# The scan's log decays as pairs of single-pass products, one behind each of four weight units

## The chip, the cores and the metric

The kernel is one program on one core of a Trainium2 chip. The metric is device time in microseconds (us) from start to end of one execution, the median of the runs. One execution was also taken by the hardware profiler; its span and its rows are what is read here.

## The reference

One layer of a streaming encoder on 256 tokens of width 2048, in float32. What the change touches is the Mamba-2 scan of the token-mixing half. Each of 64 heads has a log decay per token, `ad = dt * a`, and needs the matrix of decays between two tokens:

```python
def segsum_exp(a):
    cs = jnp.cumsum(a, axis=-1)
    diff = cs[..., :, None] - cs[..., None, :]
    return jnp.exp(jnp.where(mask, diff, -jnp.inf))
...
decay = segsum_exp(ad)
cb = jnp.einsum('bclgn,bcsgn->bgcls', cc, bc)
y_diag = jnp.einsum('bghcls,bcsghp->bclghp', cb[:, :, None] * decay, xdt)
```

The kernel computes the scan over blocks of 128 tokens instead of 64. `diff[s, l]` is the sum of `ad` over the tokens between s and l. It is made as a matrix product: a strictly triangular matrix of ones (`strict`), times `rad[k, (h, l)] = upper[k, l] * ad[k, h]`, where `upper` is a triangular matrix of ones.

## The kernel before

**Units.** Every weight matrix goes through TensorE in units of 128 x 2048 float32 values. SyncE loads a unit into one of four buffers (`raw`). ScalarE copies it, rounded to the single-pass format float32r, into `whi` (helper `hi`, L1089). VectorE subtracts to get the rest, `wlo` (helper `lo`, L1520). TensorE then runs three float32r products for each piece: high by high, low by high, high by low (`channel_unit`, L686 to L688, 48 matmuls of 256 columns; `token_unit`, L666 to L668, 24 matmuls of 512 columns). There are two buffers for `whi` and `wlo`, so `hi` of unit n+2 waits until TensorE has done unit n (`pe_used`), and TensorE waits for `lo` of the unit that it starts (`lo_ready`).

**The scan's stage (`ssd_pair`).** Eight groups of heads, numbered `grp`, with 10 units each: q = 0 to 3 make x of the group, two (k = 0, 1) make B and C, four make z. They are called units 0 to 9 of the group here. Units 10 and up are the first of the next group. Each engine has one fixed order of instructions, written out by hand; they meet at semaphores only.

- *Log decays.* GpSimd writes `rad` for 4 heads of one block (L2212, 128 x 512, one of two buffers), four times for a group. TensorE multiplies it by `strict` in full float32 into banks 3 and 2 of `aux` in turn (L895). ScalarE takes the exponential into `mt` (L1279). Products 0 and 1 are behind unit 2 (after `turn_y`, the transposes L947 of the group before), products 2 and 3 behind unit 3. `diff_done` starts at 2, so that GpSimd may write `rad` 0 and 1 of a group as soon as the buffers are free.
- *Modulation (`ada2`).* The second modulation's matrix is multiplied on VectorE while the stage runs: in four steps for a group, each of two loads of 512 KB that GpSimd issues (L2184) and four multiply-adds of 128 x 512 (L1567, L1569). GpSimd may issue the loads of step 1 only when VectorE has used those of step 0 (`ada3_used`). In GpSimd's order the loads of step 1 stand ahead of `rad` 2.
- *VectorE's order in a group:* step 0, `lo` of unit 4, step 1, `lo` of unit 5, the convolution of x (L1833, L1840; it reads units 0 to 3 from PSUM), `lo` 6, the convolution of B, `lo` 7, that of C, `lo` 8, `lo` 9, `mt` times C.B (L1865), step 2, `lo` 10, step 3, `lo` 11, y from its parts (L1875 to L1881), `lo` 12, y times the gate (L1885, `yg_ready`), `lo` 13, the modulation's row (L1677), the reciprocal of the norm (L1537), y times it (L1890, `ytok_ready`, for which `turn_y` waits).

`strict` and `upper` are parts of the tile of constants `con`, so that the profile names both `con`.

Of the kernel before, what the change touches and what calls it, by code (L numbers as in the profile page):

```python
# [8 lines left out]
F32 = mybir.dt.float32  # L9
F32R = mybir.dt.float32r  # L10
# [124 lines left out]
def build(nc, a, out, stop="all"):  # L135
    ctx = ExitStack()
    with ctx:
# [14 lines left out]
        def sem(name):  # L152
            return ctx.enter_context(nc.semaphore(name))
# [11 lines left out]
        toend = sm("toend", [P, HEADS])  # L165
        fromst = sm("fromst", [P, HEADS])
        cos2 = sm("cos2", [P, BLK, ROPE])
        sin2 = sm("sin2", [P, BLK, ROPE])
# [85 lines left out]
        yg = at("yg", 178 * KB, [P, BLK, W])  # L254
        rad = at("rad", 182 * KB, [P, 2, 4, P])
        mt = at("mt", 186 * KB, [P, BLK, HG, P])
# [154 lines left out]
        neg_a = sem("neg_a")  # L411
        adt_ready = sem("adt_ready")
        cum_ready = sem("cum_ready")
        decay_ready = sem("decay_ready")
# [232 lines left out]
        def _(pe):  # L647
# [48 lines left out]
            pe.sem_inc(pe_used, 2)  # L696
            pe.sem_inc(diff_done, 2)
            pe.sem_inc(acc_summed, 2)
# [184 lines left out]
            if on("ssd"):  # L883
                def ssd_pair(i, first):
                    for g in range(2):
                        u, bx, bb = 10 * g, 1 - g, g
                        grp = i * 2 + g

                        def log_decays(ks):

                            for k in ks:
                                pe.wait_ge(rad_ready, grp * 4 + (k + 1))
                                if k >= 2:
                                    pe.wait_ge(decay_exp, grp * 4 + (k - 1))
                                mm(aux[:, 3 - k % 2, :], strict, rad[:, k % 2, :, :].rearrange("p h l -> p (h l)"),  # L895
                                   start=True, stop=True).then_inc(diff_done, 1)

                        for q in range(4):
                            channel_unit(U_SSD, u + q, i, N_SSD, h_hi, h_lo, 4 * q, DC - 1, slab_tiles(bx))
                            if q == 0 and grp:  # L900

                                sum_slab(aux[:, 2, :], 1 - g, grp - 1 + ADA_SSD)
                            if q == 2:

                                pe.wait_ge(row_ready, grp + (ADA_SSD + 1))
                                if not (first and g == 0):
                                    turn_y(grp)
                                log_decays((0, 1))
                            if q == 3:
                                log_decays((2, 3))  # L910
                        for k in range(2):
                            channel_unit(U_SSD, u + 4 + k, i, N_SSD, h_hi, h_lo, 0, DC - 1,
                                         [(ps[:, bb, k, 0:SEQ], 0, True)], kcs=DC)
                        zout = [ps[:, bx, b, :] for b in range(BLK)]
                        token_unit(U_SSD, u + 6, i, N_SSD, h_hi, h_lo, 0, DC - 1, zout)
# [165 lines left out]
        def _(act):  # L1081
# [164 lines left out]
            if on("mla"):  # L1246
                act.wait_ge(o_read, 4)
                for q in range(4):
                    F(oT_hi[:, 4 * q:4 * q + 4, :], oT[:, 4 * q:4 * q + 4, :], ACT.Copy).then_inc(o_hi_ready, 1)
                act.wait_ge(cum_ready, 1)  # L1250
                F(toend[:, :], aux[:, 2, 0:HEADS], ACT.Exp)
# [18 lines left out]
            if on("ssd"):  # L1270
                def ssd_pair(i, first):
                    for g in range(2):
# [3 lines left out]
                        def decays(ks):  # L1276
                            for k in ks:
                                act.wait_ge(diff_done, grp * 4 + (k + 3))
                                F(mt[:, k // 2, 4 * (k % 2):4 * (k % 2) + 4, :].rearrange("p h l -> p (h l)"),  # L1279
                                  aux[:, 3 - k % 2, :], ACT.Exp).then_inc(decay_exp, 1)  # L1280
# [11 lines left out]
                        hi(U_SSD, u + 5, i, N_SSD)  # L1292
                        decays((2, 3))
                        hi(U_SSD, u + 6, i, N_SSD)
                        for t in range(4):
                            act.wait_ge(conv_done, grp * 6 + (t + 1))
                            F(xc[:, t, :], xc[:, t, :], ACT.Silu).then_inc(silu_done, 1)
# [213 lines left out]
        def _(dve):  # L1511
# [281 lines left out]
            if on("mla"):  # L1793
                for q in range(4):
                    dve.wait_ge(o_hi_ready, q + 1)
                    V.tensor_tensor(oT_lo[:, 4 * q:4 * q + 4, :], oT[:, 4 * q:4 * q + 4, :],
                                    oT_hi[:, 4 * q:4 * q + 4, :].bitcast(F32), ALU.subtract).then_inc(o_split, 1)

                dve.wait_ge(b_free, 5)
                for s in range(4):  # L1800
# [369 lines left out]
        def _(pool):  # L2170
# [23 lines left out]
            if on("ssd"):  # L2194

                pool.wait_ge(ada2_used, 4 + 8 * ADA_SSD)
                pool.wait_ge(decay_ready, 1)
                pool.wait_ge(params_in, 16 * 17)

                pool.wait_ge(pe_used, U_SSD + 2)  # L2200
                with pool.Fori(0, 4) as i:
                    S.enter(i, 4)
                    for g in range(2):
# [4 lines left out]
                        for k in range(4):  # L2208
                            if k == 2:
                                ada2(grp + ADA_SSD, 1, True)  # L2210
                            pool.wait_ge(diff_done, grp * 4 + (k + 1))
                            G.tensor_tensor(rad[:, k % 2, :, :], upper.unsqueeze(1).broadcast_to([P, 4, P]),  # L2212
                                            adt[:, k // 2, ds(hd + 4 * (k % 2), 4)].unsqueeze(2).broadcast_to([P, 4, P]),
                                            ALU.mult).then_inc(rad_ready, 1)
# [137 lines left out]
```

## Time and profile before

| | |
|---|---|
| median of 3 runs | 2778.26 us (2775.3 to 2779.2) |
| profiled execution | 2779.95 us, its span 2778.2 us |
| TensorE, matmul busy | 2365.2 us, 85% |
| VectorE busy | 2085.8 us, 75% |
| ScalarE busy | 1000.6 us, 36% |
| GpSimd busy | 864.8 us, 31% |
| the scan's stage | about 508 to 1066 us from the span's start |

PE is TensorE, PEld its weight loads, DVE VectorE, ACT ScalarE, POOL GpSimd, SP SyncE. "L895" is line 895 of the kernel before. A matmul in full float32 shows as two records. The duration that a matmul's record shows holds the way through the array; how often one follows another is read from the distance between their starts, or from the chain of waits. In brackets behind a row stands how long its engine sat idle ahead of it, and on whom it waited. "busy" in a group of rows is the sum over its instructions.

### The profile page before, as it was taken

The numbers are of one execution on the slowest core, as the hardware profiler recorded it, in microseconds if no ns is written. First come the engines' busy times: TensorE is split into PE (matmuls) and PEld (weight loads), VectorE is DVE, ScalarE is ACT, GpSimd is POOL, SyncE is SP. The second block draws the span as 40 slices with busy tenths as digits, with TensorE's granted clock in tenths as the row PEclk, the third lists the DMA queues.
The fourth block names the chain that finished last, engine by engine and source line by source line (L and its number), as shares of the span: only waits on it lengthen the run. The fifth ranks groups of instructions, "written<-read, shape, count | busy, mean of one in ns | idle before, by whom it ended". The sixth has DMA issues, their size and how long they took to land.

```text
span 2778.2 us, 37954 instructions
## 1 busy us (share of the span) xinstructions
PE 2365.2 (85%) x14324; PEld 1985.2 (71%) x14324; DVE 2085.8 (75%) x2545; ACT 1000.6 (36%) x1420; POOL 864.8 (31%) x725
## 2 busy tenths in 40 slices
PE   3789999999999999999969876676666679999990
PEld 3679989888888889999859766665566654444440
DVE  7767769778888886445575899999999786665579
ACT  1144453344444444433343222226777650000000
POOL 0000001122222221000000466665666524444343
PEclk9789999999999999999989888887777799999995
DMA  8746669766666665555645899999999959999996
GB/s 337 325 170 217 226 218 326 248 216 215 212 212 212 212 212 182 183 182 181 236 182 196 307 411 417 419 414 397 410 404 402 375 189 414 414 413 415 414 413 246
DMA packets 143722, 817.87 MB, mean 294 GB/s; under 512 B 16552, under 2 KB 19232, under 8 KB 69328
## 3 DMA queue, kind: packets, MB, share of 16 engines
q0 software_dynamic: 93200, 477.21, 43.9%
q1 hardware_dynamic: 48480, 335.95, 32.6%
q10 hardware_dynamic: 1888, 2.59, 0.3%
q8 instruction: 105, 1.72, 0.2%
q14 instruction: 49, 0.40, 0.0%
HBM read 811.46 MB, written 4.23 MB: 294 GB/s over the span
## 4 chain that ended last, share of the span: by engine, by line
PE 44%; DVE 26%; DMA 18%; issue 6%; ACT 3%; POOL 1%; ACTq 0%; DVEq 0%; POOLq 0%
DMA vrow<-in_p_vg,acc 12%; DVE rrow L2082 10%; PE ps L686 9%; PE ps L688 9%; PE ps L687 9%; DMA rrow<-in_peer_u,acc 4%; PE ps L666 3%; PE ps L668 3%; PE ps L667 3%; DVE ps L2109 3%; DVE wlo L1520 1%; DMA ada_in<-in_p_ada 1%; DVE oh L2121 1%; PE aux L938 1%; ACT whi L1089 1%
## 5 line engine op out<-in xcount | busy, mean ns | idle before, releaser
L1520 DVE TENSOR_TENSOR wlo<-raw,whi 128x2048 fp32r<-128x2048 f32 x216 | 496.9, 2302 | 336.2 <-ACT whi L1089 327.3
L1089 ACT ACTIVATE whi<-raw 128x2048 fp32r<-128x2048 f32 x216 | 412.2, 1911 | 698.1 <-PE ps L688 521.3
L2261 POOL DMA_INDIRECT rrow<-in_peer_u,acc x252 | 412.1, 1635 | 249.4 <-DVE dots L2082 121.2
L686 PE MATMUL ps<-h_hi,whi 128*128 128x256 f32 x1552 | 451.8, 291 | 1.7 <-DVE wlo L1520 1.4
L2082 DVE CUSTOM_DVE_ANT_0 rrow<-rrow,h 128x2048 f32<-128x2048 f32 x197 | 439.9, 2287 | 15.4 <-DMA rrow<-in_peer_u,acc 14.7
L2109 DVE SCALAR_TENSOR_TENSOR ps<-vrow,acc,ps 128x1024 f32<-128x1024 f32 x254 | 327.1, 1288 | 163.5 <-DMA vrow<-in_p_vg,acc 149.2
L687 PE MATMUL ps<-h_lo,whi 128*128 128x256 f32 x1552 | 439.4, 283 | 0.0
L688 PE MATMUL ps<-h_hi,wlo 128*128 128x256 f32 x1552 | 439.4, 283 | 0.0
L2261 POOL DMA_INDIRECT vrow<-in_p_vg,acc x256 | 245.6, 959 | 317.8 <-DVE ps L2109 226.7
L686 PEld LDWEIGHTS ps<-h_hi,whi 128*128 128x128 f32 x1552 | 298.2, 192 | 17.1 <-issue 8.9
L687 PEld LDWEIGHTS ps<-h_lo,whi 128*128 128x128 f32 x1552 | 298.2, 192 | 5.8 <-issue 5.7
L688 PEld LDWEIGHTS ps<-h_hi,wlo 128*128 128x128 f32 x1552 | 297.9, 192 | 0.0
L2184 POOL DMA_DIRECT2D ada_in<-in_p_ada x128 | 69.3, 542 | 700.0 <-DVEq L1671 547.2
L1029 PE MATMUL aux<-hT,rT 128*128 128x128 f32 x1792 | 239.0, 298 | 37.6 <-ACT rT L1414 37.6
L1029 PEld LDWEIGHTS aux<-hT,rT 128*128 128x128 f32 x1792 | 233.0, 214 | 45.8 <-issue 33.3
L1074 PE MATMUL aux<-vden,wt 128*128 128x512 f32 x512 | 241.1, 593 | 0.0
L1019 PE MATMUL ps<-con,rrow 128*128 128x128 f32 x880 | 155.9, 352 | 73.2 <-DMA rrow<-in_peer_u,acc 73.1
L1569 DVE SCALAR_TENSOR_TENSOR acc<-ada_in,csil,acc 128x512 f32<-128x512 f32 x240 | 186.0, 775 | 38.0 <-DMA ada_in<-in_p_ada 26.2
L1019 PEld LDWEIGHTS ps<-con,rrow 128*128 128x128 f32 x880 | 142.6, 187 | 79.8 <-DMA rrow<-in_peer_u,acc 79.8
L1104 ACT ACTIVATE st<-st,con 128x2 f32<-128x2 f32 (+1 forms) x18 | 5.2, 294 | 508.7 <-DVE st L1547 508.5
L1414 ACT ACTIVATE rT<-ps 128x1024 f32<-128x1024 f32 x112 | 111.3, 1022 | 210.9 <-PE ps L1019 208.0
L1074 PEld LDWEIGHTS aux<-vden,wt 128*128 128x128 f32 x512 | 97.7, 191 | 123.3 <-issue 123.3
(340 smaller groups left out, 4446.0 us busy)
## 6 DMA issues: line engine op xcount, KB each, us to landing
raw<-in_p_in SPq DMA_DIRECT2D x104, 1024.0 KB, 4.8
ada_in<-in_p_ada POOLq DMA_DIRECT2D x128, 512.0 KB, 5.1
vden<-in_p_vd SPq DMA_DIRECT2D x64, 1024.0 KB, 8.1
ada_in<-in_p_ada SPq DMA_DIRECT2D x32, 1024.0 KB, 9.7
raw<-in_p_so SPq DMA_DIRECT2D x32, 1024.0 KB, 4.7
raw<-in_p_mo SPq DMA_DIRECT2D x16, 1024.0 KB, 6.8
raw<-in_p_bc SPq DMA_DIRECT2D x16, 1024.0 KB, 7.0
raw<-in_p_mix SPq DMA_DIRECT2D x16, 1024.0 KB, 4.8
```

What stands on the lines that cost most here:

```text
L686: mm(o, wh, x_hi[:, k, :], start=(k == 0 and first), stop=False, skip_group_check=True)
L687: mm(o, wh, x_lo[:, k, :], start=False, stop=False, skip_group_check=True)
L688: last = mm(o, wl, x_hi[:, k, :], start=False, stop=(k == klast), skip_group_check=True)
L1019: last = nc.tensor.transpose(ps[:, half, t // 4, (t % 4) * P:(t % 4) * P + P], row_tile(r)[:, c:c + P], ident)
L1029: last = mm(aux[:, 3, j * P:j * P + P], rT[:, kc, :], hT[b][:, kc, :], start=(kc == 0), stop=(kc == DC - 1), skip_group_check=True)
L1074: last = mm(aux[:, 2 * b + n, :], wt_column(b, 2 * u + q), vden[:, u % 4, q, n * W:n * W + W], start=(u == 0 and q == 0), stop=(u == NVU - ...
L1089: F(whi[:, n % 2, :, 0:cols_], raw[:, n % 4, :, 0:cols_], ACT.Copy).then_inc(hi_ready, 1)
L1520: V.tensor_tensor(wlo[:, n % 2, :, 0:cols_], raw[:, n % 4, :, 0:cols_], whi[:, n % 2, :, 0:cols_].bitcast(F32), ALU.subtract).then_inc(lo_ ...
L1569: last = V.scalar_tensor_tensor(acc_, tile[:, kc, :], csil[:, k:k + 1], acc_, ALU.mult, ALU.add)
L2082: last = V.tensor_tensor_reduce(row, row, h2[:, b, :], 1.0, 0.0, ALU.mult, ALU.add, dots[:, k, e:e + 1])
L2109: last = V.scalar_tensor_tensor(o, row, w, o, ALU.mult, ALU.add)
L2261: return G.indirect_dma_start(out=dst, out_offset=None, in_=table, in_offset=bass.IndirectOffsetOnAxis(ap=eid_all[:, r:r + 1], axis=0))
```

## The change

The log decays `adt` are split once into a float32r part and its rest (`adt_parts`, ScalarE and VectorE, ahead of the stage in which the attention's output is projected), and GpSimd makes a float32r copy of `strict` once. Each of the four `rad` of a group is now 128 x 1024, both parts at once, in one buffer instead of two, so one instruction of GpSimd writes twice as much and must wait until the product before has been read. Each product is two float32r matmuls that add up in PSUM instead of one in float32. The products stand one each behind units 1, 2, 3 and 4; the first waits for `yg_ready` of the group before. `diff_done` starts at 1.

```diff
+        adt_parts = at("adt_parts", small[0], [P, 2, BLK, HEADS], F32R)
-        rad = at("rad", 182 * KB, [P, 2, 4, P])
+        rad = at("rad", 182 * KB, [P, 2, 4, P], F32R)
+        strict_r = at("strict_r", 195 * KB + 512, [P, P], F32R)
+        adt_hi_ready, sines_before = sines_ready, 4
+        adt_split, angles_before = angles_ready, 1
-            pe.sem_inc(diff_done, 2)
+            pe.sem_inc(diff_done, 1)
-                        def log_decays(ks):
-                            for k in ks:
-                                pe.wait_ge(rad_ready, grp * 4 + (k + 1))
-                                if k >= 2:
-                                    pe.wait_ge(decay_exp, grp * 4 + (k - 1))
-                                mm(aux[:, 3 - k % 2, :], strict, rad[:, k % 2, :, :].rearrange("p h l -> p (h l)"),
-                                   start=True, stop=True).then_inc(diff_done, 1)
+                        def log_decay(k):
+                            pe.wait_ge(rad_ready, grp * 4 + (k + 1))
+                            if k >= 2:
+                                pe.wait_ge(decay_exp, grp * 4 + (k - 1))
+                            for e in range(2):
+                                last = mm(aux[:, 3 - k % 2, :], strict_r[:, :],
+                                          rad[:, e, :, :].rearrange("p h l -> p (h l)"), start=(e == 0), stop=(e == 1))
+                            last.then_inc(diff_done, 1)
...
+                            if q == 1:
+                                if not (first and g == 0):
+                                    pe.wait_ge(yg_ready, grp)
+                                log_decay(0)
                             if q == 2:
                                 pe.wait_ge(row_ready, grp + (ADA_SSD + 1))
                                 if not (first and g == 0):
                                     turn_y(grp)
-                                log_decays((0, 1))
+                                log_decay(1)
                             if q == 3:
-                                log_decays((2, 3))
+                                log_decay(2)
                         for k in range(2):
                             channel_unit(U_SSD, u + 4 + k, i, N_SSD, h_hi, h_lo, 0, DC - 1,
                                          [(ps[:, bb, k, 0:SEQ], 0, True)], kcs=DC)
+                            if k == 0:
+                                log_decay(3)
...
+                F(adt_parts[:, 0], adt[:, :, :], ACT.Copy).then_inc(adt_hi_ready, 1)
...
-                                act.wait_ge(diff_done, grp * 4 + (k + 3))
+                                act.wait_ge(diff_done, grp * 4 + (k + 2))
...
-                        decays((2, 3))
+                        decays((2,))
                         hi(U_SSD, u + 6, i, N_SSD)
+                        decays((3,))
...
+                dve.wait_ge(adt_hi_ready, sines_before + 1)
+                V.tensor_tensor(adt_parts[:, 1], adt[:, :, :], adt_parts[:, 0].bitcast(F32), ALU.subtract)\
+                    .then_inc(adt_split, 1)
...
+                pool.wait_ge(adt_split, angles_before + 1)
+                S.step(G.tensor_copy(strict_r[:, :], strict))
+                S.wait()
...
                             pool.wait_ge(diff_done, grp * 4 + (k + 1))
-                            G.tensor_tensor(rad[:, k % 2, :, :], upper.unsqueeze(1).broadcast_to([P, 4, P]),
-                                            adt[:, k // 2, ds(hd + 4 * (k % 2), 4)].unsqueeze(2).broadcast_to([P, 4, P]),
+                            per_row = adt_parts[:, :, k // 2, ds(hd + 4 * (k % 2), 4)].bitcast(F32)
+                            G.tensor_tensor(rad[:, :, :, :],
+                                            upper.unsqueeze(1).unsqueeze(1).broadcast_to([P, 2, 4, P]),
+                                            per_row.unsqueeze(3).broadcast_to([P, 2, 4, P]),
                                             ALU.mult).then_inc(rad_ready, 1)
```

## Rows read from the trace of the kernel before

**Rows 1.** The page: TensorE's busy time, and its granted clock in 40 slices.
```profile
PE 2365.2 (85%) x14324; PEld 1985.2 (71%) x14324; DVE 2085.8 (75%) x2545; ACT 1000.6 (36%) x1420; POOL 864.8 (31%) x725
PEclk9789999999999999999989888887777799999995
```
**Rows 2.** Windows: stretch, its us, busy PE, PEld, DVE, ACT, POOL, clock, DMA.
```profile
505.00:1095.00 590.00, 582.60 (x3891) 520.50 (x3890) 464.26 (x533) 269.64 (x275) 156.08 (x136) 1.00 0.61 211
657.30:685.70 28.40, 27.64 (x210) 25.35 (x208) 23.94 (x33) 18.18 (x25) 5.86 (x6) 1.00 0.64 223
```
**Rows 3.** Groups of instructions and waits, 505 to 1095 us: busy, mean; wait, times, longest.
```profile
L895 PE MATMUL aux<-rad,con 128*128 128x512 f32 x64 | 30.1, 592 | 0.0
L2212 POOL TENSOR_TENSOR rad<-con,adt 128x512 f32<-128x512 f32 x32 | 51.1, 1614 | 0.6
PE aux L947 <- DVE yg L1890: 4.5, 8, 0.6
```
**Rows 4.** The chain of waits, 495 to 720 us: start, us, what.
```profile
534.75 1.72 PE aux L895 x4
...
657.52 1.92 ACT whi L1089
...
667.23 5.68 DMA ada_in<-in_p_ada
...
685.74 0.50 PE ps L666
...
691.28 0.23 PE ps L668
```
**Rows 5.** VectorE in order of time, one group: start, us, what, [idle ahead].
```profile
656.05 1.22 DVE L1885 TENSOR_TENSOR yg<-yg,zs 128x1024 f32<-128x1024 f32 x1
659.47 2.29 DVE L1520 TENSOR_TENSOR wlo<-raw,whi 128x2048 fp32r<-128x2048 f32 x1 [2.20 <-ACT whi L1089]
661.68 0.67 DVE L1677 TENSOR_TENSOR adarow<-aux,adarow 1x512 f32<-1x512 f32 x1
...
666.75 2.29 DVE L1520 TENSOR_TENSOR wlo<-raw,whi 128x2048 fp32r<-128x2048 f32 x1 [0.23 <-DVE acc L1569]
669.44 2.50 DVE L1569 SCALAR_TENSOR_TENSOR acc<-ada_in,csil,acc 128x512 f32<-128x512 f32 x2 [0.40 <-DMA ada_in<-in_p_ada]
672.93 1.54 DVE L1569 SCALAR_TENSOR_TENSOR acc<-ada_in,csil,acc 128x512 f32<-128x512 f32 x2 [1.00 <-DMA ada_in<-in_p_ada]
...
683.40 2.28 DVE L1520 TENSOR_TENSOR wlo<-raw,whi 128x2048 fp32r<-128x2048 f32 x1
```
**Rows 6.** GpSimd and VectorE in order of time, narrow windows within 667 to 672 us.
```profile
667.77 2.16 POOL L2212 TENSOR_TENSOR rad<-con,adt 128x512 f32<-128x512 f32 x1
...
669.44 1.05 DVE L1569 SCALAR_TENSOR_TENSOR acc<-ada_in,csil,acc 128x512 f32<-128x512 f32 x1 [0.40 <-DMA ada_in<-in_p_ada]
...
669.91 1.48 POOL L2212 TENSOR_TENSOR rad<-con,adt 128x512 f32<-128x512 f32 x1
...
670.52 1.42 DVE L1569 SCALAR_TENSOR_TENSOR acc<-ada_in,csil,acc 128x512 f32<-128x512 f32 x1
```
**Rows 7.** Durations by line, 505 to 1095 us: ns min/median/max.
```profile
L2212 POOL TENSOR_TENSOR rad<-con,adt x32: 1030/1479/2510, 509.3 to 1014.4; 128x512 f32<-128x512 f32 x32
...
L1880 DVE TENSOR_TENSOR yg<-yg,x_tok x8: 693/1091/1607, 582.9 to 1065.4; 128x512 f32<-128x512 f32 x8
...
L1879 DVE TENSOR_TENSOR yg<-yg,aux x8: 686/689/690, 582.1 to 1064.7; 128x512 f32<-128x512 f32 x8
```
**Rows 8.** VectorE in order of time, the group where step 1 comes soonest.
```profile
873.48 2.29 DVE L1520 TENSOR_TENSOR wlo<-raw,whi 128x2048 fp32r<-128x2048 f32 x1 [0.23 <-DVE acc L1569]
876.36 2.30 DVE L1569 SCALAR_TENSOR_TENSOR acc<-ada_in,csil,acc 128x512 f32<-128x512 f32 x2 [0.59 <-DMA ada_in<-in_p_ada]
878.98 1.54 DVE L1569 SCALAR_TENSOR_TENSOR acc<-ada_in,csil,acc 128x512 f32<-128x512 f32 x2 [0.32 <-DMA ada_in<-in_p_ada]
```
**Rows 9.** VectorE in order of time, behind the place where `adt_parts` is now split.
```profile
417.33 2.29 DVE L1520 TENSOR_TENSOR wlo<-raw,whi 128x2048 fp32r<-128x2048 f32 x1 [4.00 <-ACT whi L1089]
```

## The prediction, made before the change was run

> **What bounds the kernel now.** The page first: matmuls fill 85% of the span and more of its middle, and the clock row shows 9 tenths and more through slices 9 to 24, where the scan's stage lies [rows 1]. The windows next: from 505 to 1095 us TensorE is busy 582.60 of 590.00 us at a granted clock of 1.00, the level of 2.4 GHz [rows 2]. Read alone, this says that any matmul time taken away is won. The chain of waits and VectorE's own order say something else, and they decide here.
>
> I take one group of heads, the one whose x, B and C are made from 644 to 692 us. Let T0 = 657.52 us be the moment when ScalarE may copy unit 13's weights (unit 3 of this group), since TensorE has just done this group's unit 1 [rows 4]. All four log decay products lie between T0 and the start of this group's unit 6, at 685.74 [rows 4]. Two paths run there.
>
> *TensorE's path:* it is busy 27.64 of 28.40 us [rows 2], 3.44 of them in the four products (1.72 for two, four records [rows 4]); 0.6 us more it waits for the normalised y (4.5 us in 8 waits [rows 3]).
>
> *VectorE's path:* `lo` 13 starts at 659.47 behind ScalarE's copy, the row step at 661.68, `lo` 4 at 666.75 behind step 0 of the modulation, the two halves of step 1 at 669.44 and 672.93, both behind a transfer (idle 0.40 and 1.00), and after `lo` 5 and the convolution `lo` 6 runs from 683.40 to 685.68 [rows 5]. TensorE starts unit 6 0.06 us later and shows a wait there [rows 4]. So VectorE's path takes 28.16 us from T0 and ends last. Nothing on it waits for a log decay product: its transfer of 5.68 us [rows 4] depends on VectorE's own step 0. In the other groups I place the two ends within about 0.3 us of each other.
>
> **What the change takes away.** A float32 product costs 0.86 us (1.72 / 2 [rows 4]). A float32r matmul of 512 columns goes by in 0.23 (L668 [rows 4]), so a pair costs 0.46. Won: 0.40 x 32 = 12.8 us of TensorE's work. L895 has 30.1 us of records [rows 3], but these hold the way through the array. The product behind unit 1 also fills most of the 0.6 us wait for y. So TensorE is ready for unit 6 some 2 us earlier, and waits there: `lo` 6 ends when VectorE's path lets it. What is won is at most TensorE's lead over that path before: nothing in the group read here, about 0.1 us in every second group by my estimate, 0.4 us in all. Behind unit 6 no instruction is removed.
>
> **What it adds.** GpSimd's `rad` was 128 x 512, 1.03 us where nothing disturbs it [rows 7]. 128 x 1024 I take at twice that, 2.06 us. The page has no `rad` written in float32r, nor with four dimensions; bounds: 1.03 (the width is free), and 2 x 2.51 = 5.0 (the slowest one [rows 7], doubled). I take 2.06, since the quick ones are those of an undisturbed start.
>
> What counts is when these writes run. GpSimd and VectorE disturb each other. `rad` beside `lo` 4 took 2.16 us, 1.27 of them before `lo` 4 ended; a multiply-add of step 1 took 1.05 and then 1.42 us beside `rad` (two undisturbed ones take 1.54 [rows 5]), and the `rad` between them 1.48 [rows 6]. The y sum that reads two tiles from SBUF goes from 0.69 to 1.61 us, the one that reads PSUM and SBUF stays at 0.69 [rows 7]. The starts fit a turn-taking: whoever comes second waits for the whole instruction of the other, less some 0.2 us of its own start.
>
> The Trainium skill says this in "SBUF — State Buffer", section "SBUF: two separate sides": a VectorE op with two SBUF inputs and a GpSimd op that reads SBUF take the shared ports as an exclusive lock for a whole instruction. By that rule, the trace agrees; a fair split of bandwidth would make each term below about half as large, some 5 us in all.
>
> - *`rad` 0:* before, 0 and 1 ran in one go beside y's sums; now one of the same length. Nothing. The first product now waits for `yg_ready`; that multiply ends at 657.27 [rows 5], just when unit 1 ends. A tenth late costs TensorE's spare time only.
> - *`rad` 1:* may start only when product 0 has been read. T0 - 0.1 + 0.46 for the pair + some 0.4 for the array, two semaphores (estimate: 0.2 + 0.2): 658.1 to 660.1. `lo` 13 comes at 659.47 and waits 0.65 - 0.2, some 0.4 us. It lies on the path: behind it the row step, at 661.68, and the reciprocal [rows 5]. 7 groups x 0.4 = 3 us. Bounds 0 and 0.7 each.
> - *`rad` 2:* behind step 1's second load (issued by 667.7) it waits for `lo` 4 until 669.04 [rows 5] and ends by 671.1. The first half of step 1 is held 0.4 us longer than before; this is covered by the 1.00 us for which the second half waits for its load. TensorE, done with unit 3 by about 671, hardly waits.
> - *`rad` 3:* before, it ran ahead of 671.39 [rows 6] and cost nothing that counts. Now: `rad` 2's end at 671.0, product 2 and the same 0.9 us, start at 671.9, end at 673.9. The second half of step 1 comes at 672.93 and is held 1.0 - 0.2 = 0.8 us. Its distance from `lo` 4's end is 3.89 us here and 3.21 in the closest group (878.98 - 875.77 [rows 8]), where the wait would be 1.5. Mean about 0.9 x 8 = 7 us. Bounds: 0, and 2.0 each if held for a whole write, 16 us.
> - *Product 3* is behind unit 4, 6 us after `rad` 3 started: no wait. Step 2's loads are issued some 3 us later than before, and used 30 us later.
> - *Once:* the split of `adt` lies ahead of a `lo` for which VectorE idles 4.00 us [rows 9]; the copy of `strict` lies in the stage's first 14 us, before product 0. Nothing; without cover under 1 us together.
>
> Sum: 3 + 7 - 0.4 = +9.6 us. The profiled execution took 2779.95 us, 1.7 above the median of 2778.26. From it 2789.6, against the median 2787.9; I say 2788.
>
> **Rivals.**
> - *A, the forecast:* VectorE's path is as long as before plus what `rad` 1 and 3 hold up. 2788.
> - *B, no hold-up counts:* the VectorE path stands, but the writes fall between its two-input instructions, or 128 x 1024 is quicker than twice. For: both windows are narrow, 0.6 to 1 us. Against: step 1's second half comes 2 us behind `rad` 2 at most. -0.4 to +5: 2778 to 2783.
> - *C, the other side, faster:* TensorE has some 2 us to spare ahead of unit 6, and takes what VectorE's path gives back. It gives if step 1's loads land sooner: VectorE idles 0.40 + 1.00 us for them [rows 5]. The load took 5.68 us [rows 4]; from about 5 us down the gain beats the hold-up. At its best 1.4 x 7 = 10 us without any hold-up: 2768. Against: nothing in the change moves a transfer or its issue. If TensorE's 12.8 us were all won, 2765; the 0.50 at unit 6 [rows 4] speaks against it.
> - *D, `rad` much dearer:* at 5 us, `rad` 2 ends at 674, product 2 is 3 us late and `rad` 3 holds TensorE too. Twice 5 us in place of twice 2.06 adds 6 us for TensorE, less its 2 us of lead: +4 for a group, at least 2806. It decides from about 3.2 us for one write.
>
> **How the numbers follow.** A 0.57, B 0.23, C 0.09, D 0.11. The measurement tells 0.2%, 5.6 us, from no change. A from +6 to +16 is slower but for 0.03 of its chance; D is slower; B is within the bound. Faster 0.08, within 0.26, slower 0.66. The range reaches from B's lower end, 2777, to 2800, and leaves out most of C and D.
>
> **What would show it.** In the changed profile: matmul records of 512 columns for the products with 0.23 us between them; TensorE waiting for `lo` at unit 6 in every group, 1.5 to 3 us, where 0.5 stood; `lo` 13 and the second half of step 1 longer by 0.4 and 0.8 us with `rad` beside them; from T0 to `lo` 6's end 29 to 29.8 us instead of 28.16; `rad` at about 2.1 us undisturbed. It is wrong if TensorE does not wait at unit 6 (then its work was the bound), if those two instructions keep their length (B), or if it waits for `rad` ahead of product 2 or 3 by over 1 us (D).

## The result, and the profile after

The kernel after takes **2802.64 us** (median of 4 runs, 2796.66 to 2804.46) against 2777.66 for the kernel before beside it: ratio **1.0088 [1.0075, 1.01]**, about 25 us slower. The forecast was 2788, the range 2777 to 2800. The direction was right, the time was not: 15 of the 25 us have no term in the sum.

The page after, against [rows 1]: engines' busy time, and the granted clock in 40 slices.

```profile
PE 2371.8 (85%) x14324; PEld 1997.0 (71%) x14324; DVE 2090.4 (75%) x2546; ACT 1001.8 (36%) x1421; POOL 886.5 (32%) x726
PEclk9789999999999999999989978877777799999995
```

TensorE did 12.8 us less work by the forecast's count and shows 6.6 us more. The clock row tells nothing by itself: no slice of the scan's stage (slices 8 to 16) shows a digit below 9, since a slice is 70 us wide.

VectorE in order of time, the group of [rows 5]; T0 is 660.41 here. Columns as there.

```profile
662.36 2.66 DVE L1534 TENSOR_TENSOR wlo<-raw,whi 128x2048 fp32r<-128x2048 f32 x1 [3.39 <-ACT whi L1101]
...
669.83 2.29 DVE L1534 TENSOR_TENSOR wlo<-raw,whi 128x2048 fp32r<-128x2048 f32 x1 [0.23 <-DVE acc L1583]
...
672.73 2.48 DVE L1583 SCALAR_TENSOR_TENSOR acc<-ada_in,csil,acc 128x512 f32<-128x512 f32 x2 [0.61 <-DMA ada_in<-in_p_ada]
675.38 2.92 DVE L1583 SCALAR_TENSOR_TENSOR acc<-ada_in,csil,acc 128x512 f32<-128x512 f32 x2 [0.17 <-DMA ada_in<-in_p_ada]
...
687.22 2.28 DVE L1534 TENSOR_TENSOR wlo<-raw,whi 128x2048 fp32r<-128x2048 f32 x1
```

GpSimd in the same stretch, `rad` 1, 2 and 3.

```profile
660.97 1.90 POOL L2235 TENSOR_TENSOR rad<-con,adt_parts 128x1024 fp32r<-128x1024 f32 x1 [7.38 <-PE aux L899]
...
670.85 3.03 POOL L2235 TENSOR_TENSOR rad<-con,adt_parts 128x1024 fp32r<-128x1024 f32 x1
...
674.85 2.12 POOL L2235 TENSOR_TENSOR rad<-con,adt_parts 128x1024 fp32r<-128x1024 f32 x1 [0.97 <-PE aux L899]
```

`lo` 13 takes 2.66 us where 2.29 stood, beside `rad` 1. The second half of step 1 takes 2.92 instead of 1.54, beside `rad` 3. `rad` 2 waited for `lo` 4 and ends at 673.88; product 2 and 0.97 us later `rad` 3 starts. `lo` 6 ends at 689.50, 29.09 us behind T0 instead of 28.16.

TensorE's waits in the whole stage (505 to 1125 us): who waits, for whom, sum, times, longest.

```profile
PE ps L670 <- DVE wlo L1534: 21.4, 8, 2.7
...
PE aux L959 <- DVE yg L1908: 3.0, 8, 0.5
```

So TensorE waits for `lo` 6 in each of the 8 groups, as forecast. What stands behind that wait was not. The chain of waits, start, us, what:

```profile
687.31 2.21 DVE wlo L1534
689.56 0.53 PE ps L670
690.09 0.43 PE ps L671
...
692.65 0.43 PE ps L671
693.08 0.40 PE ps L672
693.47 0.23 PE ps L670
```

and windows around it, with the columns of [rows 2]:

```profile
685.00:690.00 5.00, 2.33 (x18) 2.08 (x18) 4.96 (x8) 3.38 (x5) 0.00 (x0) 0.99 0.09 34
690.00:695.00 5.00, 5.00 (x17) 3.91 (x16) 4.46 (x6) 0.00 (x0) 0.00 (x0) 0.67 0.58 213
695.00:700.00 5.00, 5.00 (x28) 4.22 (x27) 2.18 (x4) 3.37 (x3) 0.05 (x1) 1.00 0.58 211
```

Unit 6's matmuls follow each other at 0.43 us up to the ninth, the rest at 0.23. The granted clock of that window is 0.67, a mixture of its two levels (1.2 and 2.4 GHz), between windows of 0.99 and 1.00. The engine had idled 2.67 us just before. This happens in 8 of 8 groups: from the start of unit 6 to the next group's T0 it is 42.4 us, where before it is 40.8. TensorE is on the path there, so all of the 1.6 us counts.

**The account**, from the two profiled executions. T0 to the end of `lo` 6, summed over 8 groups, is 232.12 us against 222.06: **+10.1**. Behind unit 6's wait, 8 x 1.6: **+12.8**. The stage begins 2.9 us earlier and ends 19.9 later, 22.8 in all, which is their sum. The two spans differ by 24.6 us. The 2.9 won ahead of the stage and some 4.7 lost behind it, where the change does nothing, are not traced to a cause; the four executions of the kernel after lie 8 us apart.

### The profile page after: what moved, and what is told of

Its sections match the earlier page's. It is cut to its first block, busy times and chain, and to the rows that moved or that the text cites. A ratio compares the mean times of both kernels' runs of the same rounds, so it can differ in the third digit from the quotient of the medians.

```text
span 2802.8 us, 37964 instructions
## 1 busy us (share of the span) xinstructions
PE 2371.8 (85%) x14324; PEld 1997.0 (71%) x14324; DVE 2090.4 (75%) x2546; ACT 1001.8 (36%) x1421; POOL 886.5 (32%) x726
## 4 chain that ended last, share of the span: by engine, by line
PE 40%; DVE 30%; DMA 19%; issue 7%; ACT 2%; POOL 1%; DVEq 0%; ACTq 0%; POOLq 0%
DMA vrow<-in_p_vg,acc 12%; DVE rrow L2100 11%; PE ps L690 8%; PE ps L692 8%; PE ps L691 8%; DMA rrow<-in_peer_u,acc 4%; PE ps L670 4%; PE ps L671 3%; PE ps L672 3%; DVE ps L2127 3%; DVE wlo L1534 2%; DMA ada_in<-in_p_ada 2%; DVE acc L1583 2%; ACT whi L1101 1%; DVE oh L2139 1%
## 5 line engine op out<-in xcount | busy, mean ns | idle before, releaser
L1583 DVE SCALAR_TENSOR_TENSOR acc<-ada_in,csil,acc 128x512 f32<-128x512 f32 x240 | 198.7, 828 | 31.2 <-DMA ada_in<-in_p_ada 18.8
## 6 DMA issues: line engine op xcount, KB each, us to landing
ada_in<-in_p_ada SPq DMA_DIRECT2D x32, 1024.0 KB, 10.1
```

The costliest lines, as they stand in the source:

```text
L1583: last = V.scalar_tensor_tensor(acc_, tile[:, kc, :], csil[:, k:k + 1], acc_, ALU.mult, ALU.add)
```

## The experiments

A table first; each row is explained below. "T0 to lo 6" is the mean of 8 groups; "slow" counts the groups in which the clock fell at unit 6's wait. Waits are the idle time that the profile shows ahead of the matmul that waited; some expectations put the same waits up to 0.2 us longer.

| kernel | median us | ratio to before [95%] | T0 to lo 6 | wait at unit 6, sum | slow |
|---|---|---|---|---|---|
| before | 2777.7 | | 27.76 | 0.7 | 0 |
| after | 2802.64 | 1.0088 [1.0075, 1.01] | 29.02 | 21.4 | 8 |
| e1_one_pass | 2777.15 | 1.0 [0.999, 1.001] | 27.35 | 13.3 | 0 |
| e2_one_pass_fill | 2776.1 | 0.9993 [0.9983, 1.0002] | 27.36 | 0 | 0 |
| e3_after_fill (10) | 2791.59 | 1.0049 [1.0032, 1.0066] | 29.27 | 3.0 | 0 |
| e16_fill4 (4) | 2789.47 | 1.0042 [1.0028, 1.0056] | 29.09 | 13.9 | 1 |
| e12_fill1 (1) | 2802.65 | 1.0078 [1.0062, 1.0095] | 29.01 | 19.5 | 8 |
| e4_half_rad | 2780.06 | 1.0018 [1.0008, 1.0027] | 27.66 | 15.2 | 2 |
| e9_split_write | 2802.5 | 1.0082 [1.0065, 1.0099] | 29.36 | 18.4 | 8 |
| e5_two_rads | 2797.98 | 1.008 [1.0064, 1.0097] | 29.01 | 20.7 | 8 |
| e13_two_rads_old_places | 2788.16 | 1.0041 [1.0027, 1.0056] | 28.91 | 10.2 | 0 |
| e17_one_of_two_old_places | 2786.89 | 1.0036 [1.0026, 1.0046] | 28.90 | 7.1 in 5 | 0 (3 ahead of product 3) |
| e15_one_pass_late | 2775.38 | 0.9997 [0.9984, 1.001] | 27.37 | 16.7 | 2 |
| e8_no_products | 2781.17 | 1.0011 [1.0002, 1.0021] | 27.52 | 17.7 | 2 |
| e6_after_moved | 2799.37 | 1.0074 [1.0057, 1.0091] | 27.31 | 26.3 in 16, units 6 and 8 | 0 (3 at unit 8) |
| e10_moved8 | 2791.17 | 1.0042 [1.0026, 1.0059] | 27.76 | 15.4 in 16, units 6 and 8 | 0 |
| e14_half_step_moved | 2778.76 | 1.001 [1.0, 1.0019] | 27.83 | 5.0 | 0 (1 ahead of product 0) |

**Is TensorE's time worth anything by itself?** e1: the kernel before with `rad` and a copy of `strict` in float32r and one float32r matmul where the float32 one stood; GpSimd writes as little as before. The low part of the log decays is left out.

```diff
...
-mm(aux[:, 3 - k % 2, :], strict, rad[:, k % 2, :, :].rearrange("p h l -> p (h l)"),
+mm(aux[:, 3 - k % 2, :], strict_r[:, :], rad[:, k % 2, :, :].rearrange("p h l -> p (h l)"),
```

> The kernel before, with one change: each log decay product is one float32r matmul of rad (rounded, 128 x 512) instead of one in float32. The part of the log decays that is lost in rounding is left out. GpSimd's writes, their width, their places and VectorE's order are those of the kernel before; TensorE has about 2.5 us less to do in each of eight groups. Theory G (the granted clock): TensorE then waits about 2 us at unit 6, the clock falls to 1.2 GHz behind that wait as in the changed kernel (0.43 us instead of 0.23 for nine matmuls, 1.6 us a group), and less work makes the kernel slower: 2778 + 8 x 1.6 = about 2790, with 40.8 us from unit 6 to the next T0 grown to 42.4. Rival K (TensorE's work was worth something): 2778 - 8 x 2.5 = 2758. Rival N (VectorE's path holds, the clock falls only because of something else in the change): 2777 to 2778, 40.8 us as before.

Nothing is won: TensorE has some 20 us less to do (32 products at 0.23 instead of 0.86 us), and the wait at unit 6 takes up what it gains. e2 is e1 with nine matmuls of 512 columns ahead of unit 6, whose result nobody uses.

> The run before (one-pass products), with nine matmuls of 512 columns put ahead of unit 6, into a bank that is free there, of values nobody reads: about 1.9 us, which fills the wait. Theory G: the clock stays at 1.00, unit 6 to the next T0 is 40.8 us again, and the time is that of the kernel before within 2 us, 2776 to 2780: more work, some 10 us faster than without it. Rival N: equal to the run without them, or slower by what sticks out of the wait.

TensorE's wait at unit 6 in e1:

```profile
PE ps L667 <- DVE wlo L1521: 13.3, 8, 2.6
```

The clock stays at 1.00 behind these, the longest of 2.6 us among them. Had it fallen as in the kernel after, e1 would have taken about 2790 us; it took 2777.15.

**Is the idle time what costs the 12.8 us?** e3 is the kernel after with ten such filling matmuls in front of unit 6 (e12: one, e16: four).

```diff
+                        pe.wait_ge(decay_exp, grp * 4 + 3)
+                        for _ in range(10):
+                            mm(aux[:, 3, :], h_hi[:, 0, 0:P], h_hi[:, 0:2, :].rearrange("p k t -> p (k t)"),
+                               start=True, stop=True)
                         token_unit(U_SSD, u + 6...
```

> The changed kernel, with ten such matmuls (2.1 of the 2.8 us of the wait) ahead of unit 6 in every group. Theory: of the 25 us, about 13 are the slow clock behind the wait (8 x 1.6) and about 10 are VectorE's longer path (T0 to lo 6's end, 29.1 to 29.4 us instead of 27.8 to 28.3). So the clock stays up, 42.4 us becomes 40.8, T0 to lo 6 stays at 29.2, and the time is 2802.6 - 13 = 2789 to 2790. Rival (all of the 25 us is the path and the writes): 2802 or more.

> The changed kernel, with a single matmul of 512 columns (0.23 us) ahead of unit 6 instead of ten. In the changed kernel TensorE's wait there is 2.83 us in every group and the clock falls behind it each time; with one-pass products in the kernel before it was 1.5 to 2.7 us and the clock never fell. Theory G2 (the length of the idle time decides, between 2.74 and 2.83 us here): the wait is cut to about 2.6 us, the clock stays, and one matmul is worth as much as ten: 2789 to 2792. Rival D (how much TensorE does around the wait decides, and 2 us of matmuls are needed): no change, 2802.

> The changed kernel with four filling matmuls (0.9 us) ahead of unit 6: a wait of about 1.9 us. One left the clock falling in all groups (2802.7), ten kept it up (2791.6). Theory W: the shorter wait is enough in most groups, 2790 to 2796. Rival (what counts is not the idle time but something earlier in the group): 2802.

TensorE's wait at unit 6 in e3:

```profile
PE ps L670 <- DVE wlo L1538: 3.0, 8, 0.4
```

in e12:

```profile
PE ps L670 <- DVE wlo L1538: 19.5, 8, 2.4
```

and in e16:

```profile
PE ps L670 <- DVE wlo L1538: 13.9, 8, 1.7
```

Work that nobody needs makes the kernel 11 us quicker (2791.59 against 2802.64), the path to `lo` 6 being no shorter. One matmul changes nothing; four bring the clock back in 7 of 8 groups and the whole gain. So the idle time ahead of unit 6 is what costs the 12.8. What is left against the kernel before, 13 to 14.5 us, is the held VectorE path (10.6 us in e16, 12.1 in e3), in e16 one slow group, and the spread of the runs.

**Is the write's width what holds VectorE?** e4: `rad` is written 128 x 512, from the high part alone, and both matmuls read it. Everything else is the kernel after; the low part is left out.

```diff
-G.tensor_tensor(rad[:, :, :, :], ...
+G.tensor_tensor(rad[:, 0:1, :, :], ...
-          rad[:, e, :, :].rearrange("p h l -> p (h l)"), start=(e == 0), stop=(e == 1))
+          rad[:, 0, :, :].rearrange("p h l -> p (h l)"), start=(e == 0), stop=(e == 1))
```

> The changed kernel, with GpSimd writing only the high part of rad (128 x 512, 1.0 us) and both matmuls of a product reading it; the low part of the log decays is left out. Everything else, the single buffer and the places of the products too, is as in the change. Theory L: rad 1 ends before lo 13 starts and rad 3 before the second half of step 1, so T0 to lo 6 goes back from 29.2 to 27.6 to 28.2 us (10 us of the 25). What the clock does is open: TensorE's wait at unit 6 is 1.7 to 2.2 us. If only the length of the wait counts, it stays up and the time is 2777 to 2779; if it is the change's placing of the products that makes the clock fall, it falls and the time is 2788 to 2790. Rival (writes do not matter): 2800.

VectorE in order of time in e4, the two halves of step 1:

```profile
663.71 1.54 DVE L1583 SCALAR_TENSOR_TENSOR acc<-ada_in,csil,acc 128x512 f32<-128x512 f32 x2 [0.73 <-DMA ada_in<-in_p_ada]
666.25 1.80 DVE L1583 SCALAR_TENSOR_TENSOR acc<-ada_in,csil,acc 128x512 f32<-128x512 f32 x2 [1.01 <-DMA ada_in<-in_p_ada]
```

and GpSimd's `rad` 3 there:

```profile
665.68 1.04 POOL L2235 TENSOR_TENSOR rad<-con,adt_parts 128x512 fp32r<-128x512 f32 x1 [1.80 <-PE aux L899]
```

The first half of step 1 takes its own 1.54 us, the second 1.80; in the mean of the groups the path is back at 27.66, and of 25 us 4 are left. With the same products in the same places, the wide write alone carries all of the +10.1. With the shorter path TensorE's wait is 1.8 to 2.2 us instead of 2.7, and the clock falls in 2 groups instead of 8.

e9 is the kernel after with each `rad` written by two instructions of 128 x 512.

```diff
+for e in range(2):
+    last = G.tensor_tensor(rad[:, e, :, :], upper.unsqueeze(1).broadcast_to([P, 4, P]),
+                           per_row[:, e].unsqueeze(2).broadcast_to([P, 4, P]), ALU.mult)
```

> The changed kernel, with each rad write as two GpSimd instructions of 128 x 512 instead of one of 128 x 1024, the second after the first. Theory L (VectorE's instruction with two SBUF inputs waits for the whole of GpSimd's): lo 13 and the second half of step 1 can slip in between the two writes, and are held up to 1.0 us instead of 2.0. But the writes end later, so product 2 may be later. T0 to lo 6 shrinks by 0.2 to 0.6 us a group at best: 2797 to 2803. Rival S (the two share by bandwidth): no change in T0 to lo 6, 2802.

VectorE in order of time in e9, `lo` 13, the second half of step 1 and `lo` 5:

```profile
662.89 3.02 DVE L1534 TENSOR_TENSOR wlo<-raw,whi 128x2048 fp32r<-128x2048 f32 x1 [3.39 <-ACT whi L1101]
...
676.10 2.20 DVE L1583 SCALAR_TENSOR_TENSOR acc<-ada_in,csil,acc 128x512 f32<-128x512 f32 x2 [0.18 <-DMA ada_in<-in_p_ada]
678.52 2.82 DVE L1534 TENSOR_TENSOR wlo<-raw,whi 128x2048 fp32r<-128x2048 f32 x1 [0.22 <-DVE acc L1583]
```

No gain: the second half of step 1 is held less (2.20 us), `lo` 13 more (3.02), `lo` 5 is now held too (2.82), and `rad` as a whole ends later. Cutting the write in two moved the hold-up and did not shorten the path here (29.36 us); whether other places for the two halves would is not shown.

**Are the single buffer and the new places to blame?** e5 gives `rad` two buffers again; e13 also puts the products back, two behind unit 2 and two behind unit 3; e17 is e13 with one of the two matmuls of each product (low part left out).

```diff
...
+rads = [at(f"rad{j}", o * KB, [P, 2, 4, P], F32R) for j, o in enumerate((182, 154))]     # e5, e13, e17
+pe.sem_inc(diff_done, 2)                      # and ScalarE waits for k + 3
 if q == 2: ...                                # e13, e17:
+    log_decay(0)
     log_decay(1)
 if q == 3:
     log_decay(2)
+    log_decay(3)
+for e in range(1):                            # e17
```

> The changed kernel with two buffers for rad (both parts, 128 x 1024 each), so that rad 0 and 1 are written early and rad 3 right behind rad 2, as before the change; the products stay behind units 1, 2, 3 and 4. Theory L: rad 1 leaves lo 13 alone (0.4 us a group); rad 2 and 3 run in one go of 4.1 us from lo 4's end and hold both halves of step 1, so VectorE's path keeps 0.5 to 1.2 us of the hold-up: T0 to lo 6 28.5 to 29.2. With the clock falling as in the changed kernel 2794 to 2800, without 2783 to 2788. Rival (GpSimd's single buffer, not the length of its writes, is the cost): 28.0 us and 2790 or less.

> Two buffers for rad as in the run before, and the split products back at the places of the kernel before: 0 and 1 behind unit 2, 2 and 3 behind unit 3. So 11.5 us of unbroken matmuls lie ahead of the wait at unit 6, as in the runs where the clock stayed up, instead of 5.8. Theory P (the clock falls behind a wait that follows a short unbroken stretch): it stays up, 2781 to 2788, and the wait at unit 6 may be as long as in the run before. Rival (the placing has nothing to do with the clock): the clock falls in all groups or none, like in the run before.

> Two buffers for rad, 128 x 1024 each, products at the places of the kernel before, but only the high part multiplied (one matmul a product; the low part is written and not used). VectorE's path is as in the run with both parts (T0 to lo 6 29.0), where TensorE waited 1.4 us at unit 6; with 0.9 us of matmuls less it waits about 2.3 us, behind 11.5 us of unbroken matmuls. With the late places a wait of 2.2 to 2.8 us made the clock fall in 8 of 8 groups. Theory P: the clock stays up here, 2788. Theory W: it falls in most groups, 2798 to 2801.

GpSimd in e13, `rad` 2 and 3 in one go:

```profile
666.52 5.33 POOL L2229 TENSOR_TENSOR rad<-con,adt_parts 128x1024 fp32r<-128x1024 f32 x2
```

and VectorE there, the first half of step 1:

```profile
668.38 4.02 DVE L1577 SCALAR_TENSOR_TENSOR acc<-ada_in,csil,acc 128x512 f32<-128x512 f32 x2 [0.59 <-DMA ada_in<-in_p_ada]
```

Two buffers only move the hold-up: `rad` 2 and 3 run in one go and hold step 1's first half to 4.02 us (3.88 in e5). The path is 29.0 and 28.9, as with one. Yet e13 is 10 us quicker than e5: TensorE waits for `rad` ahead of product 3 (9.0 us in 8 waits), so that it has less left to wait ahead of unit 6 (10.2 us in all instead of 20.7), and the clock stays. In e17 TensorE idles up to 1.8 us ahead of product 3, by its waits:

```profile
PE aux L899 <- POOL rad L2229: 14.4, 8, 1.8
```

and by windows of e17 around one of them:

```profile
601.00:605.00 4.00, 2.97 (x24) 2.65 (x23) 3.29 (x3) 1.86 (x3) 4.00 (x2) 1.00 0.86 275
605.00:609.00 4.00, 3.27 (x19) 3.23 (x20) 3.67 (x4) 1.83 (x3) 1.65 (x3) 0.77 0.59 214
```

The clock falls at it in 3 groups of 8 (0.77 in the second window), though all eight waits are 1.75 to 1.81 us long. So a wait anywhere in this stretch can do it, a length of 1.8 us can be enough, and the length alone does not decide.

**What else decides whether the clock falls?** e15 is e1 with product 3 behind unit 4, as in the kernel after; e8 is the kernel before with the products left out.

```diff
-log_decays((2, 3))                            # e15, behind unit 3
+log_decays((2,))
+                            if k == 0:        # behind unit 4
+                                log_decays((3,))
-mm(aux[:, 3 - k % 2, :], strict, ...)         # e8
+pe.sem_inc(diff_done, 1)
```

> The kernel before with one-pass products of rounded 128 x 512 rads (the low part is left out), as in the first run of the study, but with product 3 behind unit 4 instead of unit 3, where the change has it. TensorE's work and its wait at unit 6 (1.5 to 2.7 us) are as in that run; only the unbroken stretch of matmuls ahead of the wait is 5.8 us instead of 11.5. Theory P (the place of product 3 decides on the clock): it falls in most groups, 2785 to 2790. Rival W (the length of the wait, with something not seen here): as in that run, in no group or one, 2777.

> The kernel before without the log decay products on TensorE: their waits stay, the matmuls are left out (so the decays are not computed), GpSimd still writes rad, ScalarE still takes the exponential. TensorE has 3.44 us less to do in each group. Theory G2: VectorE's path is 27.5 to 28 us as before, TensorE's wait at unit 6 is about 2.5 to 3.6 us, so in most groups the clock falls and 40.8 us behind unit 6 become 42.4: between 2777 (no group) and 2790 (all). Rival K (the products' time on TensorE was worth something): 2750.

TensorE's wait at unit 6 in e15:

```profile
PE ps L667 <- DVE wlo L1524: 16.7, 8, 2.6
```

and in e8:

```profile
PE ps L666 <- DVE wlo L1519: 17.7, 8, 2.7
```

Waits of 2.0 to 2.7 us at unit 6 met a fall of the clock in 32 of 32 groups of after, e5, e9 and e12, and waits of 1.4 to 2.7 us in only 6 of the 32 of e1, e4, e8 and e15; in e8 it fell at 2.67 and 2.39 us and not at 2.61 and 2.44. The kernels of the first kind have GpSimd's wide writes, those of the second the narrow ones. But the writes do not decide it either: e6 (below) has the wide ones and waits of 2.46 to 2.49 us at unit 8 in six groups, and the clock fell at three of them. TensorE in e6, two of these waits:

```profile
700.87 0.56 PE L670 MATMUL ps<-whi,h_hi 128*128 128x512 f32 x1 [2.47 <-DVE wlo L1534]
...
845.69 0.50 PE L670 MATMUL ps<-whi,h_hi 128*128 128x512 f32 x1 [2.48 <-DVE wlo L1534]
```

and windows of e6 behind them, with the columns of [rows 2]:

```profile
701.20:704.20 3.00, 3.00 (x8) 2.34 (x7) 2.97 (x3) 0.00 (x0) 3.00 (x2) 0.50 0.58 205
845.70:848.70 3.00, 3.00 (x13) 2.46 (x14) 2.65 (x2) 0.32 (x1) 3.00 (x2) 1.00 0.50 153
```

The traces show what differs: where in time the wait lies. Narrow windows of after, around two of the falls:

```profile
618.12:618.22 0.10, 0.10 (x1) 0.10 (x2) 0.10 (x1) 0.00 (x0) 0.00 (x0) 0.98 0.00 0
618.22:618.32 0.10, 0.10 (x1) 0.03 (x1) 0.10 (x1) 0.00 (x0) 0.00 (x0) 0.50 0.00 0
689.80:689.90 0.10, 0.10 (x2) 0.06 (x1) 0.10 (x1) 0.00 (x0) 0.00 (x0) 0.98 0.00 0
689.90:690.00 0.10, 0.10 (x2) 0.10 (x1) 0.07 (x1) 0.00 (x0) 0.00 (x0) 0.50 0.00 0
```

The falls at 618.22 and 689.90 are 71.68 us apart, and so are all eight of after, one from the next, while its waits end 71.45 to 71.86 us apart. In e5, e9 and e12 the distance is 71.68 us again, and in e9 the fall comes from 1.39 us behind the end of the wait to 0.12 ahead of it. So the clock falls at moments that recur by themselves and do not follow the end of the wait. In e6 the falls (701.17, 772.85, 1059.57) are once and four times that distance apart; they come from 0.42 us ahead of the end of the wait to 0.30 behind it. Counted on by the same distance, such moments come 0.85 to 1.24 us ahead of the end of the three waits that met no fall, in their middle. (71.68 us need not be the smallest distance: the two falls of e4 are 276.48 us apart.) A group of after lasts nearly 71.68 us, so that a bad place in one group is a bad place in the next. The 32 groups are therefore not 32 independent cases, and GpSimd's writes are not shown to touch the clock other than through the length and the place of the wait. What sets these moments, and which waits they would meet in another kernel, **stays open**. e15 rules out the place of product 3 alone.

**Can the VectorE path be relieved by moving step 1?** e6 is the kernel after with step 1 of the modulation behind `lo` 7 instead of ahead of `lo` 5, e10 with step 1 behind `lo` 8 (and GpSimd's loads for step 2 further back). e14 has two buffers, GpSimd writes `rad` 2 ahead of step 1's loads and issues the second load of step 2 further back, and VectorE does step 1's first half ahead of `lo` 5 and the second behind `lo` 8.

```diff
-ada2(slab, 1, True, g)                        # e6, e10: ahead of lo 5
+ada2(slab, 1, True, g)                        # behind lo 7 (e6), lo 8 (e10)
-ada2(grp + ADA_SSD, 2, True)                  # e10, GpSimd: behind the last rad
+ada2(grp + ADA_SSD, 2, True)                  # behind xend
-                            if k == 2:        # e14, GpSimd: rad 2 first, then the loads
+                            if k == 3:
+ada2(slab, 1, True, g, (0,))                  # e14: ahead of lo 5
+ada2(slab, 1, True, g, (1,))                  # behind lo 8
```

> The changed kernel, with step 1 of the modulation moved on VectorE from ahead of lo 5 to behind lo 7, in all groups. Its four multiply-adds and the wait for their loads (about 4 to 5 us) leave the path from T0 to lo 6, and rad 3 no longer meets them. Theory: VectorE's path falls below TensorE's, about 26.6 us from T0 to unit 6 (28.0 before), TensorE never waits at unit 6, the clock stays, and the products' smaller cost is at last won: 8 x (28.0 - 26.6) = 11 us less than before, 2767; if lo 7 or lo 8 come late instead, 2772. Rival (the saving is not to be had, as TensorE waits for rad 2 or 3, or step 2's later loads hold VectorE): 2778 or more.

> The changed kernel, with step 1 of the modulation behind lo 8 instead of lo 7 (behind lo 7 the convolution of C, and with it ScalarE's copy for lo 8, came late), and GpSimd's loads of step 2 behind xend instead of ahead of xdt, so that xdt does not wait for VectorE. T0 to unit 6 as with the move to lo 7: 27.2 us, TensorE's wait there 1.2 us. Behind unit 6 VectorE idles 4.0 us ahead of lo 9 in the changed kernel, which takes step 1's 3.1. Theory: 40.8 us from unit 6 to the next T0, so 8 x 0.8 = 6 us less than before: 2771. Rival (the second half was as tight as the first: step 2's loads or mt come late): 2777 to 2790.

> A version meant to beat both: the changed kernel with two buffers for rad, rad 2 written ahead of the loads of step 1 instead of behind them, the second half of step 1 on VectorE behind lo 8 (where it idles 2.5 us ahead of lo 9) instead of ahead of lo 5, and the second load of step 2 behind xend. Theory: lo 5 no longer waits for that half's load nor for rad 3; it is bound by ScalarE's copy, so T0 to lo 6 is 26.6 to 27.2 us instead of 28.0, TensorE waits under 1.2 us at unit 6, the clock stays, and the part behind unit 6 keeps 40.8 us: 2777 - 8 x 1.0 = 2769. Rival (the part behind unit 6 has no room, as step 1 behind lo 8 showed with 41.5 to 43 us): 2777 to 2785.

ScalarE in order of time in e6, a row of C's convolution:

```profile
696.06 0.63 ACT L1314 ACTIVATE bcT<-bcT 128x512 f32<-128x512 f32 x1 [9.47 <-DVE bcT L1857]
```

VectorE in e10, step 1 in its new place:

```profile
696.40 5.22 DVE L1583 SCALAR_TENSOR_TENSOR acc<-ada_in,csil,acc 128x512 f32<-128x512 f32 x4
```

All three were expected to beat the kernel before (2767 to 2772 us), and none did. In e6 and e10 the path to `lo` 6 is as short as before (27.31, 27.76), and the time comes back later. In e6 step 1 delays C's convolution, ScalarE waits 9.47 us for it and is late with unit 8's weights; TensorE waits up to 2.5 us a second time, and at three of these waits the clock falls. In e10 step 1 takes 5.22 us for four instructions beside GpSimd's `xdt`, and from unit 6 to the next T0 it is 41.5 to 43.0 us instead of 40.8, at the full clock. Behind unit 6 VectorE has no room either. e14 shares the half-steps out and is even with the kernel before (1.001 [1.0, 1.0019]), not better: its waits at unit 6 shrink to 0.6 to 0.7 us, but TensorE waits 8.0 us in all for the gated y (`yg`) ahead of product 0, once 2.8 us with a fall of the clock. Its waits there:

```profile
PE aux L899 <- DVE yg L1904: 8.0, 6, 2.8
```

## Why the prediction was wrong

Point by point, by its own steps:

- **What bounds the kernel now: right.** VectorE's path ends last. e1 and e15 take some 20 us from TensorE's work and win nothing. Rival C (and the 2765 if all were won) is out. Two readings in it are off, without weight in the sum: the stage lies in slices 8 to 16 of the page, and slices 21, 23 and 24 show 8 [rows 1]; and the 0.50 at unit 6 [rows 4] is the time of its first matmul, the idle time ahead of it being 0.18 us.
- **`rad` at 128 x 1024, 2.06 us: right.** Undisturbed it is 1.90 us, against 1.03. Rival D is out: TensorE hardly waits for `rad`.
- **`rad` 1, 0.4 us on `lo` 13: right,** 0.37.
- **`rad` 2, step 1's first half held 0.4 us longer: not seen.** It takes 2.48 us, 2.50 before; its load let it start 0.4 us later behind T0.
- **`rad` 3, 0.8 us on step 1 in this group, 0.9 in the mean: too low for the instruction, right for the mean path.** The second half of step 1 is 1.38 us longer. But its load did not have to be waited for (idle 0.17 instead of 1.00), and part of what is held had been idle time before. The sum of the three terms, 9.6 us, came out at 10.1. e4 shows that the writes' width carries it. Rival B is out. The Trainium skill, "SBUF — State Buffer", section "SBUF: two separate sides", has the one that comes second wait for the whole instruction of the other. The trace agrees: the second half of step 1 starts at 675.38, `rad` 3 ends at 676.97, and the half takes 2.92 us instead of 1.54.
- **TensorE's wait ahead of unit 6, 1.5 to 3 us: right,** 2.67 in this group. That the first product fills most of the wait for y was too much: 3.0 of the 4.5 us are left.
- **The step that failed** is the sentence "So TensorE is ready for unit 6 some 2 us earlier, and waits there", and after it "Behind unit 6 no instruction is removed": the wait was priced at nothing. No instruction is removed or added there, but eight of them take 0.43 instead of 0.23 us, in every group: 12.8 us without a term, which e3 takes back, and e16 in all groups but one. It should have been a rival with a price. The page's clock row has slices at 7 and 8 tenths [rows 1], so the clock does fall in other parts of this kernel; and the 1.00 of [rows 2] is a mean over 590 us that hides one such fall inside it. The trace of the kernel before shows it: TensorE's first matmul of the stage, the windows around it, and two pieces of the chain of waits behind it.

```profile
507.26 0.71 PE L753 MATMUL aux<-acc,con 128*1 128x512 f32 x1 [2.18 <-DVE acc L1569]
```

```profile
507.20:507.60 0.40, 0.34 (x1) 0.11 (x2) 0.34 (x1) 0.00 (x0) 0.00 (x0) 1.00 1.06 451
507.70:510.70 3.00, 3.00 (x11) 1.95 (x10) 3.00 (x4) 0.00 (x0) 2.42 (x4) 0.50 0.65 233
```

```profile
510.83 0.21 PE ps L688
...
511.21 0.12 PE ps L687
```

A wait of 2.18 us, of the length forecast for unit 6, and behind it a stretch at 1.2 GHz, in which matmuls of 256 columns follow each other at 0.21 instead of 0.12 us.

With both terms the sum would have been 2778.3 + 9.6 + 12.8 = 2800.7, within the spread of the four runs.

## What to carry to other kernels

When an edit takes work from an engine off the critical path, ask what its new idle time does: for TensorE a wait of about 2 us can lower the clock of what follows it, and that part may well be on the path. Count a GpSimd write as time taken from VectorE's two-input instructions beside it, by its width; here cutting it in two gave nothing back. Look at the clock in windows of a few us around a wait; the page's slices, and a mean over the stage, are too wide to show it. Equal waits in one execution are not independent cases when their period stays the same.

## What the runs showed of the hardware

- At an idle time of 2.0 to 2.7 us of a TensorE that had run at 2.4 GHz (after, e5, e9, e12), the clock fell to 1.2 GHz. In after eight matmuls of 512 columns took 0.43 us each, and then 0.23 again: 1.6 us lost each time. The Trainium skill, "TensorE: Matmul & The Clock Gate", section "Wait — 56ns, not 53.3ns?", gives 426.7 ns from start to start at the low level, with which this agrees, and 215.7 at the high one, where these traces show 0.23 us; the measurement decides.
- Idle time of the same length did not always do it: 3 of 8 waits of 1.8 us in e17, 3 of 6 of 2.5 us in e6. The longest wait at unit 6 with no fall was 2.6 us (e8), the shortest with one 1.7 (e16). The falls of one execution keep a step of their own, 71.68 us in after, e5, e9 and e12, and do not follow the ends of the waits.
- GpSimd's product with a broadcast operand goes with its width: 1.03 us for 128 x 512 and 1.90 for 128 x 1024, written in float32r as in float32 (1.04 in e4). A copy of 128 x 128 to float32r took 0.29.
